# A streaming encoder trunk on eight cores: the norm sums in four 32-column strips of TensorE's array, joined by a product of a bf16 high and low half

### What is the reference?

```python
def rmsnorm(x, g):
    y = x * lax.rsqrt(jnp.mean(x * x, axis=-1, keepdims=True) + RMS_EPS)
    return y * g

def layernorm(x, g, b):
    mu = jnp.mean(x, axis=-1, keepdims=True)
    var = jnp.mean(jnp.square(x - mu), axis=-1, keepdims=True)
    return (x - mu) * lax.rsqrt(var + LN_EPS) * g + b

def conformer_conv_branch(h, w_in, dw, dw_b, ln_g, ln_b, w_out):
    a, b, z = split(h @ w_in, 3)
    u = a * sigmoid(b)
    u = causal_depthwise_conv(u, dw, width=31) + dw_b
    u = silu(layernorm(u, ln_g, ln_b)) * silu(z)
    return u @ w_out

def multiscale_pool_branch(h, w_in, w_grp, b_grp, scale, w_out):
    u, z = split(h @ w_in, 2)
    # windows 2, 4, 8, 16, one for each group of 256 channels
    outs = [(causal_mean(u[g], window[g]) - u[g]) @ w_grp[g] for g in range(4)]
    y = (concatenate(outs) + b_grp) * scale * silu(z)
    return y @ w_out

def reference(x, ...):           # x: (2, 16384, 1024) float32
    h = x
    for i in range(4):           # conv, pool, conv, pool
        hn = rmsnorm(h, norm_g[i])
        h = h + (conv if i % 2 == 0 else pool)(hn)
    return rmsnorm(h, final_g)
```

### What does the change do?

`rms` and `stat` now use 32 stationary columns. The 8 matmuls of an RMS sum go in turn to the four strips of 32 partitions of PSUM bank 7, so that each strip holds a partial sum over two blocks, 32 times over. The 16 matmuls of 176 columns of `stat` become 8 of 352 columns in four strips, two for values and two for squares. The partial sums are then joined over the partitions: ScalarE copies the bank to bf16 (`high`), VectorE forms in one operation a tile whose first 16 rows of every strip hold that high half and whose last 16 hold what is left (`low`), and one matmul with 128 stationary columns adds everything up into bank 7 (`rms_join`; four of 176 columns in `stat_join`). The joins stand one to three projections behind the sums in TensorE's order, and the roots behind them in ScalarE's; at the start of a time tile `rms_join` follows `rms` directly. The LayerNorm's join stands behind the sixth z projection (before, the root followed the fourth).

```diff
...
@@ -217,7 +221,9 @@
 
-        m_rms, m_p, m_conv, m_stat, m_pool = map(sem, ("m_rms", "m_p", "m_conv", "m_stat", "m_pool"))
+        m_rms, m_p, m_conv, m_stat, m_pool, m_strip, m_ln = map(
+            sem, ("m_rms", "m_p", "m_conv", "m_stat", "m_pool", "m_strip", "m_ln"))
+        a_hi, v_hl, a_his, v_hls = map(sem, ("a_hi", "v_hl", "a_his", "v_hls"))
 
@@ -289,9 +295,16 @@
                 for k in range(NQ):
-                    mm = q.matmul(out=ps[7][:, 0:N[c]], lhsT=ones[:], rhs=sq[:, k, 0:N[c]],
-                                  start=(k == 0), stop=(k == NQ - 1))
-                mm.then_inc(m_rms, 1)
+                    j = 32 * (k % 4)
+                    mm = q.matmul(out=ps[7][j:j + 32, 0:N[c]], lhsT=ones[:, 0:32], rhs=sq[:, k, 0:N[c]],
+                                  start=(k < 4), stop=(k >= 4))
+                mm.then_inc(m_strip, 1)
+
+            def rms_join(t, L, c):
+                n = rms_no(t, L, c)
+                q.wait_ge(v_hl, n + 1)
+                q.matmul(out=ps[7][:, 0:N[c]], lhsT=PM[:, 15, :], rhs=hl[n % 2][:, 0:N[c]],
+                         start=True, stop=True).then_inc(m_rms, 1)
 
@@ -330,13 +343,21 @@
                 q.wait_ge(a_vsq, 8 * n + e + 1)
-                for gr in range(8):
-                    first, end = e == 0 and gr == 0, e == NQ - 1 and gr == 7
-                    q.matmul(out=ps[7][:, 0:S], lhsT=PM[:, 12, :], rhs=vph[e % 2][:, gr, :], start=first, stop=end,
-                             skip_group_check=True)
-                    mm = q.matmul(out=ps[7][:, S:2 * S], lhsT=PM[:, 12, :], rhs=sqph[:, gr, :], start=False, stop=end,
-                                  skip_group_check=True)
+                for half in range(2):
+                    for j in range(4):
+                        gr = 4 * (j % 2) + 2 * half
+                        src = (vph[e % 2] if j < 2 else sqph)[:, gr:gr + 2, :]
+                        mm = q.matmul(out=ps[7][32 * j:32 * j + 32, 0:2 * S], lhsT=PM[:, 12, 0:32], rhs=src,
+                                      start=(e == 0 and half == 0), stop=(e == NQ - 1 and half == 1))
                 mm.then_inc(m_stat, 1)
+
+            def stat_join(g):
+                q.wait_ge(v_hls, conv_no(g) + 1)
+                for i in range(2):
+                    for h in range(2):
+                        mm = q.matmul(out=ps[7][:, i * S:i * S + S], lhsT=PM[:, 13 + i, :], rhs=hl[0][:, h * S:h * S + S],
+                                      start=(h == 0), stop=(h == 1))
+                mm.then_inc(m_ln, 1)
 
@@ -415,20 +436,26 @@
             q.wait_ge(g_const, 1)
+            q.wait_ge(d_pm, 16)
             for g in range(NG):
...
                             rms(t - 1, 4, 2)
+                            rms_join(t - 1, 4, 2)
                         rms(t, 0, 0)
+                        rms_join(t, 0, 0)
                     for c in range(3):
...
                                 rms(t, 0, 1 + e)
+                                rms_join(t, 0, 1 + e)
                             elif c == 0 and e == 0:
                                 rms(t, L, 2)
+                            elif c == 0:
+                                rms_join(t, L, 2)
                     for e in range(2, NQ):
@@ -448,12 +475,16 @@
                                 stat(g, 7)
+                            if c == 0 and e == 5:
+                                stat_join(g)
                 else:
...
                                 rms(t, L, 2)
+                            if h == 0 and b == 2:
+                                rms_join(t, L, 2)
                     for c in range(3):
@@ -463,20 +494,38 @@
                             rms(t, L + 1, c - 1)
+                        if c and e == 3:
+                            rms_join(t, L + 1, c - 1)
             rms(NT - 1, 4, 2)
+            rms_join(NT - 1, 4, 2)
 
...
                 if e == 0 and n:
-                    q.wait_ge(m_rms, n)
+                    q.wait_ge(m_strip, n)
                 if L == 0:
...
                 q.activation(out=sq[:, e, 0:N[c]], in_=x_sb[c][:, e, :], func=AF.Square).then_inc(a_sq, 1)
+
+            def high(t, L, c):
+                n = rms_no(t, L, c)
+                q.wait_ge(m_strip, n + 1)
+                if n:
+                    q.wait_ge(v_hl, n)
+                if n >= 3:
+                    q.wait_ge(v_hls, (n - 3) // 15 * 2 + min((n - 3) % 15 // 6 + 1, 2))
+                q.activation(out=hi[:, 0:N[c]], in_=ps[7][:, 0:N[c]], func=AF.Copy).then_inc(a_hi, 1)
+
+            def high_stat(g):
+                t, L, _ = layer(g)
+                q.wait_ge(m_stat, 8 * conv_no(g) + 8)
+                q.wait_ge(v_hl, rms_no(t, L, 2) + 1)
+                q.activation(out=hi[:, 0:2 * S], in_=ps[7][:, 0:2 * S], func=AF.Copy).then_inc(a_his, 1)
 
@@ -517,7 +566,7 @@
                 n = conv_no(g)
-                q.wait_ge(m_stat, 8 * n + 8)
+                q.wait_ge(m_ln, n + 1)
                 q.activation(out=s1[:], in_=ps[7][:, 0:S], func=AF.Square).then_inc(a_mu2, 1)
@@ -544,9 +593,11 @@
                     if t:
+                        high(t - 1, 4, 2)
                         root(t - 1, 4, 2)
...
                         square_x(t, 0, 0, e)
+                    high(t, 0, 0)
                     root(t, 0, 0)
@@ -555,11 +606,14 @@
                             if L == 0 and c == 0:
+                                high(t, 0, 1 + e)
                                 root(t, 0, 1 + e)
...
                             elif c == 0 and e == 0:
+                                high(t, L, 2)
+                            elif c == 0:
                                 root(t, L, 2)
@@ -574,6 +628,8 @@
                             if c == 0 and e == 3:
+                                high_stat(g)
+                            if c == 0 and e == 5:
                                 ln_root(g)
@@ -594,13 +652,30 @@
                 for c in range(1, 3):
+                    high(t, L + 1, c - 1)
                     root(t, L + 1, c - 1)
...
                         square_x(t, L + 1, c, e)
+            high(NT - 1, 4, 2)
             root(NT - 1, 4, 2)
...
         def vector_program(q):
+            def low(t, L, c):
+                n = rms_no(t, L, c)
+                q.wait_ge(a_hi, n + 1)
+                if n >= 2:
+                    q.wait_ge(m_rms, n - 1)
+                q.scalar_tensor_tensor(out=hl[n % 2][:, 0:N[c]], in0=hi[:, 0:N[c]], scalar=pcol(P_LOW),
+                                       in1=ps[7][:, 0:N[c]], op0=ALU.mult, op1=ALU.add).then_inc(v_hl, 1)
+
+            def low_stat(g):
+                t, L, _ = layer(g)
+                q.wait_ge(a_his, conv_no(g) + 1)
+                q.wait_ge(m_rms, rms_no(t, L, 2) + 1)
+                q.scalar_tensor_tensor(out=hl[0][:, 0:2 * S], in0=hi[:, 0:2 * S], scalar=pcol(P_LOW),
+                                       in1=ps[7][:, 0:2 * S], op0=ALU.mult, op1=ALU.add).then_inc(v_hls, 1)
+
             def norm(g, c, ks=range(NQ)):
@@ -725,13 +800,18 @@
                         if t:
+                            low(t - 1, 4, 2)
                             final(t - 1, 2)
+                        low(t, 0, 0)
                         norm(g, 0)
...
                             if L == 0 and c == 0:
+                                low(t, 0, 1 + e)
                                 norm(g, 1 + e)
+                            elif c == 0 and e == 0:
+                                low(t, L, 2)
                             elif c == 0 and e == 1:
@@ -742,6 +822,7 @@
                     evict_v(g, 7)
+                    low_stat(g)
                     ln_var(g)
@@ -762,12 +844,15 @@
                         add(g, c, e)
+                        if e == 2:
+                            low(t, L + 1, c - 1)
                         if e == 5:
...
                             next_norm(t, L, c - 1, range(6, 8))
+            low(NT - 1, 4, 2)
             final(NT - 1, 2)
@@ -1051,7 +1136,7 @@
     prm[:, P_MASK] = 0.0 if start else 1.0
-    pm = np.zeros((128, 13, 128), np.float32)
+    pm = np.zeros((128, NPM, 128), np.float32)
     tt = np.arange(128)
@@ -1063,6 +1148,9 @@
     pm[:, 12, :] = (i[:, None] % P == i[None, :] % P) / 1024.0
+    for m in range(2):
+        pm[64 * m:64 * m + 64, 13 + m, :] = (i[:64, None] % P == i[None, :] % P) / 2.0
+    pm[:, 15, :] = 1.0 / 16.0
     out = {k: v for k, v in common.items() if k != "prm"}
@@ -1119,6 +1207,7 @@
     i = np.arange(128)
+    prm[:, P_LOW] = -1.0 * (i % 32 >= 16)
     prm[:, P_DELTA:P_DELTA + 128] = 0.5 * (i[:, None] // P == i[None, :] // P)
```

More of the change, by code:

```diff
@@ L47 @@
 P_DELTA = 233
-NPRM = 361
+P_LOW = 361
+NPRM = 362
+NPM = 16
 def w_conv(j, i):
@@ L172, in build_program @@
     prm_d = nc.dram_tensor("prm", [128, NPRM], F32, kind="ExternalInput").ap()
-    pm_d = nc.dram_tensor("pm", [128, 13 * 128], F32, kind="ExternalInput").ap()
+    pm_d = nc.dram_tensor("pm", [128, NPM * 128], F32, kind="ExternalInput").ap()
```

(4 more changed lines are left out.)

### Where does the old version spend its time?

How to read it: one execution, slowest core, us unless ns; L and a number is a source line. 1 busy time by engine, 2 the same in 40 slices (tenths; PEclk the granted TensorE clock), 3 DMA queues, 4 the chain that set the end, 5 groups by cost and what they waited for, 6 DMA issues and landing times.

```text
span 2660.1 us, 35420 instructions; the slowest of 8 cores (2626.9 to 2660.1 us)
## 1 busy us (share of the span) xinstructions
PE 2096.7 (79%) x12184; PEld 1116.3 (42%) x12184; DVE 1499.6 (56%) x1589; ACT 817.8 (31%) x1279; POOL 809.0 (30%) x559
## 2 busy tenths in 40 slices
PE   4788569989559678956998865976896599886697
PEld 1455235455225335522545522443552254552353
DVE  4465663574682447477247479244747825647815
ACT  4114323314323331332331242234134234124233
POOL 4454130164222015432105442210643221444000
PEclk9899789999879889987999987997998799998899
DMA  7683023443013644311334411265431133541122
GB/s 173 121 160 69 27 40 52 70 85 78 28 29 55 147 113 85 72 38 29 59 54 87 89 32 32 36 122 145 86 79 36 28 51 53 94 91 33 32 39 93
DMA packets 177707, 189.27 MB, mean 71 GB/s; under 512 B 118176, under 2 KB 128640, under 8 KB 173568
## 3 DMA queue, kind: packets, MB, share of 16 engines
q0 software_dynamic: 48336, 93.77, 21.7%
q1 hardware_dynamic: 129200, 93.24, 13.6%
HBM read 209.97 MB, written 21.56 MB: 87 GB/s over the span
## 4 chain that ended last, share of the span: by engine, by line
PE 55%; DVE 19%; issue 9%; ACT 6%; DMA 5%; SPq 3%; POOL 2%; DVEq 0%; ACTq 0%; POOLq 0%
PE ps L304 15%; PE ps L361 12%; DVE slot L611 11%; PE ps L413 11%; PE ps L375 6%; PE ps L321 5%; PE ps L292 3%; DVE tmp L689 3%; DMA out<-vreg 2%; ACT vreg L533 2%; DVE x L709 2%; SPq L927 2%; DVE vreg L624 1%; DVE u L642 1%; PE ps L396 1%
## 5 line engine op out<-in xcount | busy, mean ns | idle before, releaser
L304 PE MATMUL ps<-slot,wr 128*128 128x512 bf16 (+1 forms) x2304 | 509.6, 380 | 109.7 <-DVE u L642 78.7
L788 POOL DMA_DIRECT2D wr<-w x308 | 166.6, 547 | 1260.4 <-PE ps L304 418.7
L361 PE MATMUL ps<-slot,wr 128*128 128x512 bf16 (+1 forms) x2304 | 485.6, 362 | 9.1 <-ACT slot L510 9.1
L795 POOL TENSOR_TENSOR cw<-band,prm_sb 128x5120 bf16<-128x5120 f32 x48 | 449.7, 9369 | 93.0 <-PE ps L321 86.0
L611 DVE SCALAR_TENSOR_TENSOR slot<-x,prm_sb,rr 128x512 bf16<-128x512 f32 (+1 forms) x288 | 457.2, 1760 | 33.4 <-ACT rr L494 33.4
L304 PEld LDWEIGHTS ps<-slot,wr 128*128 128x128 bf16 x2304 | 231.9, 102 | 367.4 <-issue 166.5
L479 ACT ACTIVATE sq<-x 128x512 bf16<-128x512 f32 (+1 forms) x360 | 200.7, 587 | 486.4 <-DVE x L709 426.5
L413 PE MATMUL ps<-vreg,wr 128*128 128x512 bf16 (+1 forms) x1152 | 256.6, 381 | 106.3 <-DVE x L709 62.8
L292 PE MATMUL ps<-sq,ones 128*128 128x512 bf16 (+1 forms) x360 | 112.2, 473 | 271.3 <-ACT sq L479 271.3
L361 PEld LDWEIGHTS ps<-slot,wr 128*128 128x128 bf16 x2304 | 218.6, 98 | 207.7 <-issue 11.4
L702 DVE SCALAR_TENSOR_TENSOR slot<-ps,bs,slot 128x512 bf16<-128x512 f32 (+1 forms) x144 | 101.7, 707 | 347.0 <-ACT slot L510 346.2
(11 more groups left out here) (49 smaller groups left out, 1627.2 us busy)
## 6 DMA issues: line engine op xcount, KB each, us to landing
wr<-w POOLq DMA_DIRECT2D x308, 256.0 KB, 5.7
uph<-u SPq DMA_DIRECT2D x384, 45.0 KB, 2.3
vreg<-vph SPq DMA_DIRECT2D x384, 44.0 KB, 2.2
x<-x SPq DMA_DIRECT2D x12, 1024.0 KB, 7.8
wr<-wps POOLq DMA_DIRECT2D x48, 256.0 KB, 3.7
out<-vreg SPq DMA_DIRECT2D x12, 1024.0 KB, 10.5
rb<-lnd SPq DMA_DIRECT2D x6, 1408.0 KB, 8.0
band<-band SPq DMA_DIRECT2D x48, 160.0 KB, 2.8
```

The lines of the kernel that those rows point to most:

```text
L304: mm = q.matmul(out=o[:, 0:N[c]], lhsT=wr[:, w, k * 128:k * 128 + 128], rhs=hn(g, c)[:, k, :], start=(k == 0), stop=(k == NQ - 1))
L361: mm = q.matmul(out=o[:, 0:N[c]], lhsT=wr[:, w, k * 128:k * 128 + 128], rhs=hn(g, c)[:, k, :], start=(k == 0), stop=(k == NQ - 1))
L795: q.tensor_tensor(out=cw[w][:].rearrange("r g (c i) -> r g c i", i=P), in0=band[w][:].rearrange("r (g i) -> r g i", i=P).unsqueeze(2) .to_ ...
```

### How long did it take before?

| | before |
|---|---|
| time, median of 3 runs | 2673.21 us (2654.98 to 2847.89) |
| span of the profiled execution, slowest core | 2660.1 us (cores: 2626.9 to 2660.1) |
| granted TensorE clock, mean of that core | 0.909 |
| busy: TensorE, VectorE, ScalarE, GpSimd | 2096.7, 1499.6, 817.8, 809.0 us |
| L292, the RMS sums: share of the chain that ended last | 3% |
| L292, matmuls of 512 and 384 columns | 360, busy 112.2 us |
| L335 and L337, LayerNorm sums, 176 columns | 384 each, busy 63.5 us each |
| L502, ScalarE from a PSUM bank, 512 columns | 597 ns |
| L642, VectorE from a PSUM bank, 512 columns | 679 ns |
| L709, VectorE's add from a PSUM bank, 512 columns | 699 ns |

### Faster or slower?

Run time went up by 3.2%.

| | before | after |
|---|---|---|
| median of all runs | 2715.03 us | 2753.27 us |
| ratio of undisturbed runs, 95% interval | | 1.0322 (1.0259 to 1.0384) |
| span of the profiled execution, slowest core | 2660.1 us | 2752.8 us |
| granted TensorE clock, mean of that core | 0.909 | 0.887 |
| TensorE matmuls, busy | 2096.7 us | 2074.0 us |

Both medians include runs in which the cores of one die were granted a lower clock than the others; the ratio leaves such runs out. The kernel became 3.2% slower, outside the forecast range. TensorE has less to do, and its clock is lower.

The account below looks back on a forecast made before the run. TensorE, VectorE and their handovers were taken to set the end in turn around the sums. Costs of 64 us against 61 us of gain, with a slight lean to slow, gave 2680 us, range 2638 to 2728 us.

Parts of the forecast that it names:

- five of the eight groups of sums lie in slack and give nothing: Convolution steps: five groups of LayerNorm sums fall in TensorE's wait of about 2.1 us for VectorE, so shortening them gains nothing.
- The first wait for the table: Kernel start: TensorE's first instruction waits for the table with the join's weights; a lean to the slow side, no size given.
- the RMS sums hold 80 us of the chain, some 50 go: RMS sums (L292, 3% of the chain): strips and join turn 3.26 us into about 1.2, some 50 of 80 us saved.
- 23 later by the join and two projections: LayerNorm's root: waits for two more z projections (3.45 us) and a 0.3 us join, 6 x 3.8 = 23 us lost.
- 11 earlier by shorter sums: LayerNorm's last two groups of sums, ahead of the root: 0.9 us saved each, 11 us over six conv layers.
- Chunk 2's sum of a pool layer: Pool layers: copy, VectorE operation and one more projection delay the scaling by about 2.5 us, 15 us over six layers.
- 10 sums with the join right behind them: Time tile starts: copy, low half and handovers lie open behind each sum, 10 x 1.5 = 15 us lost.
- The 11 us for VectorE's low halves: RMS sums of chunks 0 and 1: low halves take 0.7 us of an often pace-setting VectorE, about 11 us lost.
- the forecast's RMS terms: RMS sums: some 50 us gained, against costs of 15 (chunk 2), 15 (time tile starts) and 11 us (low halves).
- The strongest slower way: Strips do not run side by side, sums keep their time, all costs stay: about 2735 us; slower by over 2% 0.14.

### Why was the prediction wrong?

**The main cause.** Shortening the LayerNorm sums inside the convolution steps made the steps slower. A step is the work on one block of 128 channels: its projections for the three chunks, the sums of an earlier block, a convolution. In it TensorE must wait for VectorE before it can project the third chunk, and VectorE gets there only when GpSimd's build of 9.24 us is over. That wait did not move. With the sums done sooner, TensorE stood idle for 2.91 us instead of 2.11 in most steps, and the pair of projections behind the gap ran more often in part at the lower of the clock's two levels (1.2 instead of 2.4 GHz). At full clock the pair takes 2.76 us; of 30 such pairs 19 did so before and 4 after. The mean of these matmuls went from 364 to 412 ns, the mean clock over the steps of one such layer from 0.95 to 0.89, and the steps of six layers from 618.1 to 648.5 us, a third of the 92.7 us between the spans.

Two runs show that this is the cause. Leaving out three quarters of those sums from the kernel before, and adding nothing, made it 1.0% slower (ratio 1.0104, 1.0065 to 1.0143) with the same 412 ns. Adding 13 useless matmuls of 160 columns behind each shortened sum made the changed kernel (rid of its start wait) 32 us faster, with 359 ns. The Trainium skill, page "TensorE: Matmul & The Clock Gate", section "HAM oscillation — how this bites in real kernels", tells of gaps in TensorE's work that let its clock fall, so that the work behind them pays; these traces agree in kind, at 408 ns without and 359 ns with the useless matmuls.

**The step "five of the eight groups of sums lie in slack and give nothing".** It saw the wait rightly and stopped there. The price was not zero but about +30 us in the trace (+28 us in the run that left sums out). A gap that the engine must keep for others was counted as free in both directions. This step and the one on the RMS sums, below, failed most.

**The first wait for the table.** It was named as a lean to the slow side and given no time. The table's load, issued at 9.91 us, takes 44.14 us to land; TensorE's first matmul starts at 54.29 us instead of 17.43, and 26.4 us of lag are left at the third sum. With the join's constant weights written by a memset, the ratio was 1.0257 instead of 1.0322 and the third sum stood at 53.7 us instead of 79.1. The trace of the kernel before already had this load, issued at 9.9 us and 42.6 us to landing, but nothing at the start waited for it.

**The step "the RMS sums hold 80 us of the chain, some 50 go".** That strips run side by side was right: 8 matmuls of 512 columns took 0.61 us at full clock, and the join 0.22. The old sum at full clock took 1.89 us in the timelines, so four strips were 3.1 times as fast. The Trainium skill, page "TensorE: Matmul & The Clock Gate", section "Measured speedup vs the span model", has 2.38 times for three column tiles; no run here has three.

What was wrong is the price of a sum. It was taken from two sums that both ran at half clock (3.26 and 2.73 us), although the forecast spoke of full clock too. In the stretch of the first of them, the sum took up the time at half clock and the 56 projections behind it ran at 209 ns each. With the sum short, the half clock fell on the 16 projections behind it, at 328 ns each, and up to the scaling 0.65 us were won, not 2. Even with three quarters of every RMS sum left out and no join at all, the kernel before gained only 0.6% (ratio 0.9941, 0.9883 to 0.9999), 16 us and at most 31, where this arithmetic has 60.

**The costs that were priced.** Those that the traces let one measure held. The LayerNorm's root came 12.8 us later over six layers, measured from the last convolution; the forecast had 23 later by the join and two projections and 11 earlier by shorter sums, so 12. Chunk 2's sum of a pool layer reached its scaling 2.2 us later (6.5 against 4.26), forecast 2.5. At the start of the second and of the third time tile, the stretch from the first of four sums to the first projection behind the last took 4.6 and 8.3 us longer than before; forecast were 6 each. (The forecast counted 10 sums with the join right behind them; the kernel has 12.) The 11 us for VectorE's low halves were not measured by themselves.

**What the RMS half costs alone.** With strips and joins for the RMS sums only and no start wait, the ratio was 1.0108 (1.0048 to 1.0168), 29 us, where the forecast's RMS terms came to a gain of 9 (50 less 15, 15 and 11). In its trace, the stretches of the six pool layers from chunk 2's sum to the next layer's first sum took 681.1 us, 28.5 more than before. TensorE's idle time, with the later scaling in it, explains 12.7 of these; in the rest TensorE's work took longer, with a mean granted clock of 0.93 instead of 0.96. That the shorter sum brought the clock down there too is likely, but no run isolates it. The same stretches took 669.2 us in the changed kernel without the start wait, so their cost also depends on what the conv layers do.

**What the misses add up to.** The forecast had 7 us of loss over 2673 us, and the ratio of 1.0322 is 86, so 79 were missed. The steps (30 us instead of none), the RMS half (29 us of loss instead of 9 of gain) and the start wait (17 us by the ratios, 26 in the trace, instead of none) are together 85 to 94 us more than forecast. The sum is rough, because the parts influence one another through the clock.

**The rivals named.** The strongest slower way, strips that do not run side by side, is not what happened, although its 2735 us lay nearest to the result. The time came out slow for reasons that the forecast had counted as nothing or as gain.

### What carries over to other kernels?

An engine whose clock follows its load is not sped up by taking work out of it ahead of a wait that stays: look at what ends the gap behind the work, and at the clock of the matmuls behind the gap. Price a removed matmul at no more than its full-clock time, also where the trace shows it at half clock: in the stretch measured here, what followed inherited the slow time. When a change gives an existing load its first early reader, look up when it is issued and how long it takes behind the queue; a constant is better written by a memset.

### What did the runs show of the hardware?

- Filler pays: 390 matmuls per execution whose result nobody reads took the changed kernel, rid of its start wait, from a ratio of 1.0257 to 1.0138, although each step's filler took 1.07 us of TensorE. It won back all of the steps' loss (641.9 us without it, 616.1 with it; 618.1 in the kernel before).
- A small change was enough: with TensorE's usual gap at 2.1 us the projections behind it had a mean of 364 ns, with 2.9 us 412 ns. The work ahead of the gap shrank at the same time; which of the two the clock answered to was not separated.
- Four strips of 32 columns with 128 rows each ran side by side with four different moving operands: 8 matmuls of 352 columns took 0.41 us of the chain.
- VectorE's copy of 128x32 elements at the head of a step took 8.9 us when GpSimd's build of 9.24 us was running and 0.17 us when it was not. This is what TensorE's wait in a step rests on; what the two engines contend for was not tested.
